# A hybrid attention and mixture-of-experts step: the last stage with two plain gathers, sums on TensorE and statistics on ScalarE, and attention probabilities divided before they are turned

## The chip, the core and the metric

The kernel runs on one core of one Trainium2 chip. A core has TensorE (PE in the rows; its weight loads are PEld), VectorE (DVE), ScalarE (ACT), GpSimd (POOL) and SyncE (SP), each with an instruction stream of its own that runs in order, and 16 DMA engines. SBUF is the working memory; PSUM takes TensorE's results, and DVE and ACT read it. The engines wait for each other through semaphores. The metric is the time of one execution in microseconds, and every time below is in microseconds unless another unit stands with it.

## The reference

One layer over a prompt of 2048 tokens and a sample of 64, in float32. What matters here, cut to its core:

```python
p = jnp.exp(logits - m)                                     # windowed attention, 8 heads of 64
probs = p / (jnp.sum(p, -1, keepdims=True) + jnp.exp(sink - m))
out = jnp.einsum('bckgqs,bcskd->bcqkgd', probs, v)
...
mix = jnp.concatenate([attn, conv], -1) @ w_out
x = layer_norm(ALPHA * x + (1 + g1) * mix, ln1_g, ln1_b)
h2 = x * (1 + sc2) + sh2
ff = hier_moe(h2, ...)          # top-2 of 16 experts: each token gets the sum of two experts' rows
x = layer_norm(ALPHA * x + (1 + g2) * ff, ln2_g, ln2_b)     # the last stage
```

`conv` is a gated depthwise convolution with 31 taps. The layer norms run over 1024 channels.

## The kernel before

Tokens stand in 17 tiles: tile 0 is the sample with 64 rows, tiles 1 to 16 are 128 prompt tokens each. The program has stages with barriers between them. The change touches two.

`mix` (about 60 to 862 us) is attention, convolution and the first layer norm. Its loop runs a pipeline by hand: in iteration i each engine works on tile i (j0: input projection), i-1 (j1: scores, probabilities, convolution taps), i-2 (j2: output projection) and i-3 (j3: layer norm, router). The order on each engine is the order of the code in its `step`; nothing is scheduled. Places that matter:

- ACT makes `probs` = exp(scores) for 8 heads with row sums `den` (L1076). TensorE transposes pairs of heads (L1394, the step "p"), ACT copies them out as `pT` (L1105), and TensorE multiplies them with the values into the bank "pv" (L1584). After that TensorE transposes the gate ("u") and the next input tile ("x"), ACT casts the latter to `hT_hi` (L1122), and DVE takes the remainder `hT_lo` (L1299).
- DVE takes `rden`, the reciprocal of `den` (L1272), among its taps. `spread` lets TensorE spread `rden` over partitions into a PSUM bank "r" (L1464); ACT copies it to `o_norm` (L1129), and in the next iteration DVE multiplies the values by it (L1229). ACT casts the result to `mixT_hi` (L1014), and GpSimd takes the remainder `mixT_lo` (L909).
- Ahead of that multiplication DVE computes the convolution norm's statistics and its shift (L1226), for which ACT waits before it makes `y_tok` (L1006). ACT's next instruction is the cast to `mixT_hi`.
- Transposes share two PSUM banks in the order of the list `TURNS`, and `before` finds what a bank held last.

`finish` (from about 1403 us to the end) is the last stage. For each tile GpSimd issues two indirect gathers of 128 rows of 4 KB from `expert_rows`: the first plain (L2270), the second, after the first has landed, added to it by the DMA (L2274). DVE multiplies the sum by a gate row (L2329). TensorE adds it to the residual `x1` in PSUM with an identity matrix (L2377, L2379). DVE takes statistics (L2337 to L2342), GpSimd the power -1/2 (L2280), DVE a shift (L2347), ACT normalises out of PSUM into `y_rows` (L2317), DVE multiplies by the gain (L2352) and adds the left half of the offset (L2354), GpSimd the right half (L2287), and SP stores the tile (L2258).

## Time and profile before

| | us |
|---|---|
| median of 3 runs | 1526.51 (1523.59 to 1528.07) |
| the profiled execution's own time | 1528.06 |
| its span, first to last instruction | 1526.3 |
| PE, DVE, ACT, POOL busy | 1302.6, 1269.0, 777.7, 703.2 |

The profiled execution's time is 1.8 us more than its span, and 1.55 us above the median of the runs. A busy sum covers stages with different limits, so the table does not say what one stage is worth; the rows below are taken stage by stage.

### The profile page before, as it was taken

What the parts mean: (1) busy time and instruction counts of PE and PEld (TensorE: products, weight loads), DVE (VectorE), ACT (ScalarE), POOL (GpSimd) and SP (SyncE); (2) the same over time, 40 slices, a digit from 0 to 9 for tenths busy, and PEclk for the clock granted to TensorE, in tenths of its full rate; (3) what the DMA queues carried; (4) which work ended last, traced back from release to release, by engine and by line L of the source; (5) the groups of instructions that cost most, each with busy time, mean ns of one, the idle gap of its engine ahead of it and who ended that gap; (6) DMA issues with size and microseconds to landing.
All of it is one profiled execution on the core that took longest, in us unless ns stands there. A gap on an engine that the chain in (4) does not pass through costs nothing. (4 is left out here: it accounts for less than half of the span.)

```text
span 1526.3 us, 25848 instructions
## 1 busy us (share of the span) xinstructions
PE 1302.6 (85%) x8231; PEld 721.1 (47%) x8231; DVE 1269.0 (83%) x3124; ACT 777.7 (51%) x1327; POOL 703.2 (46%) x530
## 2 busy tenths in 40 slices
PE   5488899999999999999996537999999999996665
PEld 3345455555555555555554323444444444442221
DVE  2527799999999999999998487999999999993688
ACT  2412244334444444334444206898988888884122
POOL 0112256676776766677765422222222222211786
PEclk9789999999999999999998768999999999998798
DMA  9965431111111101111111195659993554222896
GB/s 310 300 211 178 156 122 50 56 42 56 56 56 56 56 29 42 56 43 56 42 48 42 69 330 187 248 202 331 338 383 107 191 186 149 107 109 87 211 253 199
DMA packets 106688, 219.40 MB, mean 144 GB/s; under 512 B 11796, under 2 KB 71000, under 8 KB 104547
## 3 DMA queue, kind: packets, MB, share of 16 engines
q1 hardware_dynamic: 82662, 141.23, 27.3%
q0 software_dynamic: 11808, 43.00, 10.0%
q10 hardware_dynamic: 12125, 34.01, 5.7%
q8 instruction: 50, 0.82, 0.2%
q14 instruction: 43, 0.35, 0.1%
HBM read 166.68 MB, written 51.56 MB: 143 GB/s over the span
## 5 line engine op out<-in xcount | busy, mean ns | idle before, releaser
L1159 DVE SCALAR_TENSOR_TENSOR y_sum<-uT,w_dw_cols,y_sum 128x128 f32<-128x128 f32 (+1 forms) x1780 | 461.7, 343 | 0.0
L2107 DVE SCALAR_TENSOR_TENSOR w_gate_up_lo<-w_gate_up_ring,w_gate_up_hi 128x2048 f16<-128x2048 f16 x96 | 219.5, 2288 | 35.8 <-ACT w_gate_up_hi L2029 35.3
L2029 ACT ACTIVATE w_gate_up_hi<-w_gate_up_ring 128x2048 f16 x96 | 182.8, 1906 | 53.9 <-issue 52.8
L1401 PE MATMUL bank<-w_in_hi,hT_hi 128*128 128x512 f16 (+3 forms) x544 | 194.3, 357 | 10.6 <-ACT late L998 9.6
L2010 POOL COPY slot_index<-slot_token 128x1 int32 (+1 forms) x48 | 57.9, 1205 | 309.9 <-PE eturn L2171 305.5
L1401 PE MATMUL bank<-w_in_lo,hT_hi 128*128 128x512 f16 (+3 forms) x544 | 194.2, 357 | 0.0
L1401 PE MATMUL bank<-w_in_hi,hT_lo 128*128 128x512 f16 (+3 forms) x544 | 194.0, 357 | 0.0
L2150 PE MATMUL ps_up<-w_gate_up_hi,slot_rowsT_hi 128*128 128x512 f16 x384 | 147.2, 383 | 26.2 <-DVE slot_rowsT_lo L2132 26.0
L2150 PE MATMUL ps_up<-w_gate_up_lo,slot_rowsT_hi 128*128 128x512 f16 x384 | 146.8, 382 | 0.0
L2150 PE MATMUL ps_up<-w_gate_up_hi,slot_rowsT_lo 128*128 128x512 f16 x384 | 146.6, 382 | 0.0
L2138 DVE SCALAR_TENSOR_TENSOR w_down_lo<-w_down_ring,w_down_hi 128x2048 f16<-128x2048 f16 x48 | 109.6, 2284 | 4.1 <-ACT w_down_hi L2083 3.8
L1401 PE MATMUL bank<-w_out_hi,mixT_hi 128*128 128x512 f16 (+1 forms) x272 | 103.1, 379 | 2.1 <-DVE mixT_lo L1358 2.1
L1401 PE MATMUL bank<-w_out_hi,mixT_lo 128*128 128x512 f16 (+1 forms) x272 | 103.1, 379 | 0.0
L1401 PE MATMUL bank<-w_out_lo,mixT_hi 128*128 128x512 f16 (+1 forms) x272 | 103.1, 379 | 0.0
L1129 ACT COPY o_norm<-turn 128x512 f32<-128x512 f32 (+1 forms) x17 | 9.8, 574 | 175.1 <-PE turn L1464 175.1
L2083 ACT ACTIVATE w_down_hi<-w_down_ring 128x2048 f16 x48 | 91.8, 1913 | 7.1 <-issue 4.0
L1105 ACT COPY pT<-turn 128x512 f32<-128x512 f32 x60 | 33.8, 587 | 102.4 <-PE turn L1394 102.4
L1401 PEld LDWEIGHTS bank<-w_in_hi,hT_hi 128*128 128x128 f16 (+1 forms) x544 | 54.4, 100 | 61.6 <-issue 16.7
L1401 PEld LDWEIGHTS bank<-w_in_hi,hT_lo 128*128 128x128 f16 (+1 forms) x544 | 54.3, 100 | 50.6 <-issue 1.5
L2150 PE MATMUL ps_out<-w_down_hi,actT_hi 128*128 128x512 f16 x192 | 73.5, 383 | 2.7 <-DVE actT_lo L2114 2.7
L1401 PEld LDWEIGHTS bank<-w_in_lo,hT_hi 128*128 128x128 f16 (+1 forms) x544 | 54.3, 100 | 45.4 <-issue 1.4
L2379 PE MATMUL ps_v<-expert_pick,ident 128*128 128x512 f32 (+1 forms) x68 | 41.8, 701 | 37.2 <-DVE expert_pick L2329 37.2
(302 smaller groups left out, 2873.2 us busy)
## 6 DMA issues: line engine op xcount, KB each, us to landing
expert_rows<-out_rows ACTq DMA_DIRECT2D x48, 512.0 KB, 3.1
late<-in_w_ada SPq DMA_DIRECT2D x22, 1024.0 KB, 7.3
w_gate_up_ring<-in_w_gate SPq DMA_DIRECT2D x16, 1024.0 KB, 8.7
w_gate_up_ring<-in_w_up SPq DMA_DIRECT2D x16, 1024.0 KB, 11.6
w_down_ring<-in_w_down SPq DMA_DIRECT2D x16, 1024.0 KB, 12.3
x_h<-in_x_prompt SPq DMA_DIRECT2D x16, 512.0 KB
x_res<-in_x_prompt SPq DMA_DIRECT2D x16, 512.0 KB, 3.5
hidden<-late SPq DMA_DIRECT2D x16, 512.0 KB, 2.6
```

The source lines that it names most:

```text
L1105: last = act.copy(pT[:, f % 2].rearrange("p h k q -> p (h k) q"), w[:, :, :])
L1129: act.copy(o_norm[:, :, :n], turn_bank("r", 0)[:, :, :n]).then_inc(r_copied, 1)
L1159: dve.scalar_tensor_tensor(total, u, w, y_sum[:, c, :n], ALU.mult, ALU.add).then_inc(taps_done, 1)
L1401: mm = pe.matmul(out, x[xp][:, k, :n], w[wp][:, k, cols], start=(k == 0 and wp == xp), stop=(k == KD - 1 and xp == 1))
L2010: pool.tensor_copy(index[:, c:c + 1], K["slot_token"][:, tile_at(j)]).then_inc(index_ready, 1)
L2029: act.activation(gate_up_parts[0][:, at, k:k + KD // 2, :, :].rearrange("p k a n -> p (k a n)"), w_gate_up[:, bass.ds(b, 1), k:k + KD // 2 ...
L2083: act.activation(down_parts[0][:, c, :, :].rearrange("p k n -> p (k n)"), w_down[:, bass.ds(b, 1), :, :].rearrange("p b k n -> p (b k n)") ...
L2107: dve.scalar_tensor_tensor(flat[1], w_gate_up[:, bass.ds(b, 1), k, :, :].rearrange("p b k a n -> p (b k a n)"), W_SCALE, flat[0], ALU.mult ...
L2138: dve.scalar_tensor_tensor(flat[1], w_down[:, bass.ds(b, 1), :, :].rearrange("p b k n -> p (b k n)"), W_SCALE, flat[0], ALU.mult, ALU.subt ...
L2150: mm = pe.matmul(out, x, w, start=(k == 0 and xp == wp), stop=(k == blocks - 1 and xp == 1))
L2379: pe.matmul(ps_v[b][h][:n, :], ident[:n, :n], picked[:n, pb, cols], start=False, stop=True).then_inc(added, 1)
```

## The change

In `mix`, `spread`, its bank "r", ACT's copy and DVE's multiplication are gone. After DVE's reciprocal, ACT multiplies each head's probabilities by it in place, 8 instructions, and TensorE's transposes of the probabilities wait for that instead of for the exponentials. ACT casts `mixT_hi` straight from the bank "pv" (`values_in`), and DVE, not GpSimd, takes the remainder `mixT_lo` from there.

In `finish`, both gathers are plain and independent, into a ring of 5 pairs. TensorE sums each pair into PSUM (`sums`), DVE multiplies by the gate row out of PSUM, and TensorE adds the residual (`residual`, one tile behind). ACT copies the result to SBUF with its row sum, makes the negative mean and squares the centred rows with their row sum. DVE adds epsilon, GpSimd takes the power -1/2, and DVE makes the output in two passes over 1024 columns. The ring of output tiles grows from 3 to 5.

```diff
 TURNS = [...
-         ("p", 0, 1), ("p", 1, 1), ("p", 2, 1), ("p", 3, 1), ("u", 0, 0), ("x", 0, -1), ("x", 1, -1), ("r", 0, 1)]
+         ("p", 0, 1), ("p", 1, 1), ("p", 2, 1), ("p", 3, 1), ("u", 0, 0), ("x", 0, -1), ("x", 1, -1)]
...
# mix, GpSimd
-                        pool.wait_ge(oT_hi_ready, count(1, j, 1))
-                        pool.tensor_tensor(mixT[1][:, 0:4, :n], o_norm[:, :, :n], mixT[0][:, 0:4, :n], ALU.subtract).then_inc(oT_ready, 1)
...
# mix, ScalarE
-                        act.wait_ge(o_ready, count(1, j, 1))
+                        act.wait_ge(pv_done, count(4, j, 4))
...
-                        act.copy(mixT[0][:, 0:4, :n], o_norm[:, :, :n]).then_inc(oT_hi_ready, 1)
+                        act.copy(mixT[0][:, 0:4, :n], values_in(n)).then_inc(oT_hi_ready, 1)
...
+                        act.wait_ge(rden_ready, count(1, j, 1))
+                        for h in range(HEADS):
+                            act.activation(probs[:n, h, lo:hi], probs[:n, h, lo:hi], ACT.Copy, scale=rden[:n, h:h + 1]).then_inc(norm_ready, 1)
                         for f in range(4):
                             act.wait_ge(p_turned, count(4, j, f + 1))
...
-                        act.wait_ge(r_turned, count(1, j, 1))
-                        act.copy(o_norm[:, :, :n], turn_bank("r", 0)[:, :, :n]).then_inc(r_copied, 1)
...
# mix, VectorE
-                        dve.wait_ge(r_copied, count(1, j, 1))
-                        dve.wait_ge(pv_done, count(4, j, 4))
-                        dve.tensor_tensor(o_norm[:, :, :n], OB["pv"][:].rearrange("p (g q) -> p g q", g=GROUP)[:, :, :n], o_norm[:, :, :n],
-                                          ALU.mult).then_inc(o_ready, 1)
+                        dve.wait_ge(oT_hi_ready, count(1, j, 1))
+                        dve.tensor_tensor(mixT[1][:, 0:4, :n], values_in(n), mixT[0][:, 0:4, :n], ALU.subtract).then_inc(oT_ready, 1)
...
# mix, TensorE
-                            pe.wait_ge(probs_ready, count(8, j, 2 * f + 2))
+                            pe.wait_ge(norm_ready, count(8, j, 2 * f + 2))
                             turn_in(i, "p", f, [(2 * e + kt, probs[:n, 2 * f + e, kt * P:kt * P + nk], n, nk)
...
-                    if j1 is not None:
-                        spread(i, j1)
...
-PICK_RING, Y_RING, SUM_RING = 7, 3, 4
+PICK_RING, Y_RING = 5, 5
...
# finish, GpSimd
+                def pick(t):
+                    b = t % PICK_RING
+                    if t >= PICK_RING:
+                        pool.wait_ge(summed, 2 * (t - PICK_RING) + 2)
+                    for s in range(2):
+                        pool.indirect_dma_start(out=picked[:, b, s, :], out_offset=None, in_=expert_rows[:, :],
+                                                in_offset=bass.IndirectOffsetOnAxis(ap=K["pair_slot"][:, t, s:s + 1], axis=0)).then_inc(both_picked[b], 16)
+                for t in range(PICK_RING - 1):
+                    pick(t)
                 for t in range(TILES):
+                    if t + PICK_RING - 1 < TILES:
+                        pick(t + PICK_RING - 1)
+                    pool.wait_ge(eps_added, t + 1)
+                    pool.tensor_tensor(small[:n, b, 4:5], small[:n, b, 3:4], mhalf[:n, :], ALU.pow).then_inc(rstd_ready, 1)
...
# finish, ScalarE, for each tile
+                    act.wait_ge(added, 2 * t + 2)
...
+                    act.activation(y[:n, yb, :], ps_v[t % 2][:n, :], ACT.Copy, accum_out=small[:n, b, 0:1]).then_inc(copied, 1)
+                    act.wait_ge(copied, t + 1)
+                    act.activation(small[:n, b, 1:2], small[:n, b, 0:1], ACT.Copy, scale=-1.0 / D).then_inc(mean_ready, 1)
...
+                    act.activation(square[:n, :], y[:n, yb, :], ACT.Square, bias=small[:n, b, 1:2], accum_out=small[:n, b, 2:3]).then_inc(squared, 1)
...
# finish, VectorE
+                        dve.wait_ge(summed, 2 * t + h + 1)
...
+                        dve.tensor_tensor(gated_rows[:n, t % 2, cols], ps_s[t % 2][:n, cols], rows[:n, 0 if t == 0 else 1, cols], ALU.mult).then_inc(gated, 1)
+                def variance(t):
+                    dve.wait_ge(squared, t + 1)
+                    dve.tensor_scalar(small[:n, b, 3:4], small[:n, b, 2:3], D * EPS_SCALED, None, ALU.add).then_inc(eps_added, 1)
+                def norm(t):
+                    dve.scalar_tensor_tensor(y[:n, yb, :], y[:n, yb, :], small[:n, b, 1:2], rows[:n, 2, :], ALU.add, ALU.mult).then_inc(gained, 1)
+                    dve.wait_ge(rstd_ready, t + 1)
+                    dve.wait_ge(gained, t + 1)
+                    dve.scalar_tensor_tensor(y[:n, yb, :], y[:n, yb, :], small[:n, b, 4:5], rows[:n, 3, :], ALU.mult, ALU.add).then_inc(offset_added, 1)
+                for t in range(TILES + 2):
+                    if t < TILES:
+                        gate(t)
+                    if t >= 2:
+                        variance(t - 2)
+                        norm(t - 2)
...
# finish, TensorE: sums(t) waits for both gathers, residual(t) for the gated rows
+                        for s in range(2):
+                            mm = pe.matmul(ps_s[t % 2][:n, cols], ident[:n, :n], picked[:n, b, s, cols], start=(s == 0), stop=(s == 1))
+                        mm.then_inc(summed, 1)
...
+                        pe.matmul(ps_v[t % 2][:n, cols], ident[:n, :n], x1[:n, cols], start=True, stop=False)
+                        pe.wait_ge(gated, 2 * t + h + 1)
+                        pe.matmul(ps_v[t % 2][:n, cols], ident[:n, :n], gated_rows[:n, t % 2, cols], start=False, stop=True).then_inc(added, 1)
+                for t in range(TILES + 1):
+                    if t < TILES:
+                        sums(t)
+                    if t >= 1:
+                        residual(t - 1)
```

Three places show how instructions move. On ScalarE, in one steady iteration of `mix`, before (`late` holds the residual and router tiles, `turn` the transposed blocks):

```order
L1083 ACTIVATE gate<-bank 128x512
L1090 COPY late<-turn 128x512 x2
L1105 COPY pT<-turn 128x512 x4
L1112 ACTIVATE uT<-turn 128x4x128
L1122 CAST hT_hi<-turn 128x512 x2
L1129 COPY o_norm<-turn 128x512
```

The same place on ScalarE in the changed kernel:

```order
L1084 ACTIVATE gate<-bank 128x512
L1091 COPY late<-turn 128x512 x2
L1098 ACTIVATE probs<-probs,rden 128x256 x8
L1110 COPY pT<-turn 128x512 x4
L1117 ACTIVATE uT<-turn 128x4x128
L1127 CAST hT_hi<-turn 128x512 x2
```

Eight scalings now stand ahead of the four copies to `pT`, and the copy to `o_norm` after the casts is gone. On VectorE, in the last stage, one steady tile before (`expert_pick` holds the gathered rows, `final_rows` the gate, gain and offset rows):

```order
L2337 BN_STATS f_stat<-ps_v 128x6 x2
L2340 BN_AGGR f_aggr<-f_stat 128x2
L2342 TENSOR_SCALAR f_small<-f_aggr 128x1
L2329 TENSOR_TENSOR expert_pick<-expert_pick,final_rows 128x512 x2
L2347 SCALAR_TENSOR_TENSOR f_small<-f_aggr,f_small 128x1
L2352 TENSOR_TENSOR y_rows<-y_rows,final_rows 128x1024
L2354 TENSOR_TENSOR y_rows<-y_rows,final_rows 128x512
```

And one steady tile on VectorE in the changed kernel, twice over:

```order
L2290 TENSOR_TENSOR gated_rows<-ps_s,final_rows 128x512 x2
L2295 TENSOR_SCALAR f_small<-f_small 128x1
L2299 SCALAR_TENSOR_TENSOR y_rows<-y_rows,f_small,final_rows 128x1024
L2302 SCALAR_TENSOR_TENSOR y_rows<-y_rows,f_small,final_rows 128x1024
L2290 TENSOR_TENSOR gated_rows<-ps_s,final_rows 128x512 x2
```

The nine instructions become five: the statistics are gone, and the first pass over the output tile stands directly ahead of the second. On TensorE, in the last stage, one tile before is two products of `x1` and two of the gathered rows; in the changed kernel it is this (`ps_s` takes the sums, `ps_v` the residual):

```order
L2321 MATMUL ps_s<-expert_pick,ident 128x512 x4
L2332 MATMUL ps_v<-w_gate_up_ring,ident 128x512
L2334 MATMUL ps_v<-gated_rows,ident 128x512
L2332 MATMUL ps_v<-w_gate_up_ring,ident 128x512
L2334 MATMUL ps_v<-gated_rows,ident 128x512
```

Four more products stand ahead of the four that were there, and the sums are of the tile after the one whose residual follows.

## Rows read from the trace of the kernel before

**Rows 1.** Busy time by stretch: us, then PE, PEld, DVE, ACT, POOL, clock, DMA share, GB/s.

```profile
150.00:880.00 730.00, 671.64 (x4789) 385.23 (x4781) 647.86 (x2310) 294.64 (x739) 475.20 (x340) 0.97 0.18 60
1390.00:1527.00 137.00, 80.73 (x160) 29.48 (x157) 93.82 (x157) 29.71 (x42) 94.07 (x68) 0.83 0.76 201
```

**Rows 2.** Instructions that touch o_norm: durations min/median/max, first and last start.

```profile
L1229 DVE TENSOR_TENSOR o_norm<-bank,o_norm x16: 425/678/679, 164.0 to 808.9; 128x512 f32<-128x512 f32 x15, 128x256 f32<-128x256 f32 x1
```

**Rows 3.** Who waited for whom in one tile of mix: us in total, times, longest.

```profile
DVE hT_lo L1299 <- ACT hT_hi L1122: 1.5, 2, 1.3
...
DVE gate L1280 <- PE bank L1401: 0.7, 1, 0.7
PE bank L1401 <- ACT late L998: 0.7, 1, 0.7
...
DVE small L1240 <- POOL late L877: 0.2, 1, 0.2
...
DVE small L1215 <- PE turn L1394: 0.2, 1, 0.2
```

**Rows 4.** VectorE in that tile and the next reciprocal: start, us, what, idle before.

```profile
425.33 0.68 DVE L1229 TENSOR_TENSOR o_norm<-bank,o_norm 128x512 f32<-128x512 f32 x1
...
441.55 0.20 DVE L1272 RECIPROCAL rden<-den 128x8 f32<-128x8 f32 x1
...
452.73 0.69 DVE L1299 TENSOR_TENSOR hT_lo<-turn,hT_hi 128x512 f16<-128x512 f32 x1 [1.34 <-ACT hT_hi L1122]
...
484.32 0.20 DVE L1272 RECIPROCAL rden<-den 128x8 f32<-128x8 f32 x1
```

**Rows 5.** ScalarE in the same tile: start, us, what, idle before.

```profile
426.12 0.61 ACT L1014 CAST mixT_hi<-o_norm 128x512 f16<-128x512 f32 x1
...
435.57 0.51 ACT L1076 ACTIVATE probs<-probs,nmax 128x257 f32<-128x257 f32 x1
435.98 0.19 ACT L1076 ACTIVATION_READ_ACCUMULATOR probs<-probs,nmax 128x1 f32 x1
...
446.61 1.07 ACT L1105 COPY pT<-turn 128x512 f32<-128x512 f32 x2 [5.56 <-PE turn L1394]
```

**Rows 6.** TensorE, the spreading of the reciprocals in the same tile.

```profile
420.59 1.09 PE L1464 MATMUL turn<-ident,rden 128*64 128x128 f32 x16
```

**Rows 7.** Last stage, instructions that touch y_rows: durations min/median/max, first and last start.

```profile
L2352 DVE TENSOR_TENSOR y_rows<-y_rows,final_rows x17: 1208/1217/2284, 1430.1 to 1518.5; 128x1024 f32<-128x1024 f32 x16, 64x1024 f32<-64x1024 f32 x1
...
L2287 POOL TENSOR_TENSOR y_rows<-y_rows,final_rows x17: 1277/1307/1862, 1434.1 to 1520.9; 128x512 f32<-128x512 f32 x16, 64x512 f32<-64x512 f32 x1
```

**Rows 8.** Last stage, instructions that touch expert_pick, in the same columns.

```profile
L2329 DVE TENSOR_TENSOR expert_pick<-expert_pick,final_rows x34: 672/682/2239, 1415.4 to 1511.5; 128x512 f32<-128x512 f32 x32, 64x512 f32<-64x512 f32 x2
L2270 POOL DMA_INDIRECT expert_pick<-expert_rows,pair_slot x17: 947/977/992, 1403.9 to 1488.7; - x17
L2274 POOL DMA_INDIRECT expert_pick<-expert_rows,pair_slot x17: 1548/2658/2682, 1408.5 to 1502.2; - x17
```

**Rows 9.** Last stage, the power on GpSimd, in the same columns.

```profile
L2280 POOL TENSOR_TENSOR f_small<-f_small,mhalf x17: 549/1049/1553, 1422.8 to 1516.0; 128x1 f32<-128x1 f32 x16, 64x1 f32<-64x1 f32 x1
```

**Rows 10.** DMA queues from 1400 to 1527 us: packets, MB, share of 16 engines.

```profile
q0 software_dynamic: 4896, 17.83, 62.7%
q1 hardware_dynamic: 2384, 8.65, 16.7%
```

**Rows 11.** DMA queue of the gathers from 980 to 1390 us, in the same columns.

```profile
q0 software_dynamic: 5760, 20.97, 14.9%
```

**Rows 12.** Start of the last stage, in the columns of Rows 1.

```profile
1403.00:1415.00 12.00, 1.94 (x2) 0.29 (x2) 0.00 (x0) 0.00 (x0) 7.01 (x6) 0.50 0.60 151
```

**Rows 13.** TensorE, identity products at two granted clocks.

```profile
1403.25 1.94 PE L2377 MATMUL ps_v<-x,ident 64*64 64x512 f32 x2 [3.91 <-PEq L1963]
...
1487.62 0.59 PE L2377 MATMUL ps_v<-w_gate_up_ring,ident 128*128 128x512 f32 x1
1488.05 1.02 PE L2379 MATMUL ps_v<-expert_pick,ident 128*128 128x512 f32 x2
```

More of the change, by code:

```diff
@@ L536, in before @@
     at = [(x, y) for x, y, _ in ring].index((name, n))
+    half = at % 2
     m, c = i
     while True:
-        at -= 2
+        at -= 1
         if at < 0:
@@ L544, in before @@
                 return None
+        if at % 2 != half:
+            continue
         what, number, lag = ring[at]
@@ L635, in mix @@
         pT_ready = sem("pT_ready")
-        r_copied = sem("r_copied")
+        norm_ready = sem("probs_normed")
         oT_hi_ready = sem("oT_hi_ready")
@@ L1455, in join @@
                     pe.matmul(score[1][:n, 0, 0:NR], part_logits[:, :n], M["regroup"][:], start=True, stop=True).then_inc(logits_joined, 1)
-                def spread(i, j):
-                    n = rows_of(j)
-                    pe.wait_ge(rden_ready, count(1, j, 1))
-                    wait_bank(pe, TURNS, i, "r", 0)
-                    for g in range(GROUP):
-                        for s in range(KV):
-                            x = KV * g + s
-                            mm = pe.matmul(turn_bank("r", 0)[s * HD:(s + 1) * HD, g, :n], rden[:n, x:x + 1].to_broadcast([n, HD]),
-                                           ident[:n, :n], start=True, stop=True)
-                    mm.then_inc(r_turned, 1)
                 def turn_h2(i, j):
@@ L1550, in step @@
                         if j2 is not None:
-                            pe.wait_ge(o_ready, count(1, j2, 1))
+                            pe.wait_ge(oT_ready, count(1, j2, 1))
                         elif j1 is not None:
@@ L2277, in power @@
-                def power(t):
-                    b, n = t % SUM_RING, rows_in(t)
-                    pool.wait_ge(stats, 4 * t + 4)
-                    pool.tensor_tensor(small[:n, b, 1:2], small[:n, b, 0:1], mhalf[:n, :], ALU.pow).then_inc(rstd_ready, 1)
-                def offset(t):
-                    yb, n = t % Y_RING, rows_in(t)
-                    if t == 0:
-                        pool.wait_ge(rows_loaded, 64)
-                    pool.wait_ge(gained, t + 1)
-                    pool.tensor_tensor(y[:n, yb, 512:D], y[:n, yb, 512:D], rows[:n, 3, 512:D], ALU.add).then_inc(right_added, 1)
@@ L2307, in _ @@
-                offset(TILES - 1)
+                    if t >= PICK_RING:
[5 more added lines that the diff above has]
+                    pick(t)
@@ L2311, in _ @@
                 for t in range(TILES):
-                    b, n, yb = t % SUM_RING, rows_in(t), t % Y_RING
-                    act.wait_ge(shift_ready, t + 1)
+                    b, n, yb = t % 4, rows_in(t), t % Y_RING
+                    act.wait_ge(added, 2 * t + 2)
                     if t >= Y_RING:
                         act.wait_ge(y_stored[yb], 16 * (t // Y_RING))
-                    for h in range(2):
-                        act.activation(y[:n, yb, h * 512:(h + 1) * 512], ps_v[b][h][:n, :], ACT.Identity,
-                                       scale=small[:n, b, 1:2], bias=small[:n, b, 2:3]).then_inc(normed, 1)
+                    if t >= 4:
+                        act.wait_ge(offset_added, t - 3)
@@ new lines, in _, with sums, residual @@
+            @block.tensor
+            def _(pe):
+                def sums(t):
+                    b, n = t % PICK_RING, rows_in(t)
+                    pe.wait_ge(both_picked[b], 32 * (t // PICK_RING + 1))
+                    for h in range(2):
+                        cols = slice(h * 512, (h + 1) * 512)
+                        if t >= 2:
+                            pe.wait_ge(gated, 2 * (t - 2) + h + 1)
+                        for s in range(2):
+                            mm = pe.matmul(ps_s[t % 2][:n, cols], ident[:n, :n], picked[:n, b, s, cols], start=(s == 0), stop=(s == 1))
+                        mm.then_inc(summed, 1)
+                def residual(t):
+                    n = rows_in(t)
+                    g, x1 = x1_tile(F, W, t)
+                    pe.wait_ge(F["x1_loaded"][g], 16 * len(X1_GROUPS[g]))
+                    for h in range(2):
+                        cols = slice(h * 512, (h + 1) * 512)
+                        if t >= 2:
+                            pe.wait_ge(copied, t - 1)
+                        pe.matmul(ps_v[t % 2][:n, cols], ident[:n, :n], x1[:n, cols], start=True, stop=False)
+                        pe.wait_ge(gated, 2 * t + h + 1)
+                        pe.matmul(ps_v[t % 2][:n, cols], ident[:n, :n], gated_rows[:n, t % 2, cols], start=False, stop=True).then_inc(added, 1)
```

135 lines of the change are left out of this document (33 added, 102 removed).

## The prediction

> **What bounds the kernel now.** I read the busy time by stretch first, because a whole-program share mixes stages. The stretch from 150 to 880 us, which is `mix`, has TensorE busy 671.64 of 730 us and VectorE 647.86: two engines nearly full, so what is taken from one counts only until the other, or a loop through both, becomes the longer. The last 137 us have VectorE at 93.82, TensorE at 80.73 and the DMA engines at a share of 0.76 [rows 1].
>
> In `mix` I then took one steady tile. DVE's reciprocals stand at 441.55 and 484.32, so a tile takes 42.77 us [rows 4]. In the waits of that tile TensorE loses 0.7 to ACT's copy of the old output, and DVE loses 1.5 to the cast of x (one wait of 1.34), 0.7 to the projection, and twice 0.2 [rows 3]. TensorE is the bound: DVE's waits sum to 2.6 us.
>
> In `finish`, DVE's pass over the whole tile starts 17 times between 1430.1 and 1518.5, or every 5.53 us [rows 7]. Its own instructions swell: the gate product takes 0.68 in the median and 2.24 at most, and the second gather's issue takes 1.55 on GpSimd at the least but 2.66 in the median [rows 8]. The DMA queues say that the accumulating gather is dear. A packet of q0 costs 0.627 x 127 x 16 / 4896 = 0.26 us here [rows 10], but 0.149 x 410 x 16 / 5760 = 0.17 us where all gathers are plain [rows 11]. With 288 such packets and 140 of q1 (0.142 us each) a tile now needs 5.9 us of 16 DMA engines. So DMA and DVE bound the stage together.
>
> **`finish`, step by step.** *DMA.* With two plain gathers a tile needs (288 x 0.17 + 140 x 0.142) / 16 = 4.3 us, if the plain price holds here; at today's price it would stay at 5.9.
>
> *VectorE.* The new loop is two gate products out of PSUM, the epsilon, a first pass, a wait for the power, a second pass. A product of 512 columns from PSUM takes 0.68 [rows 2], the epsilon I take at 0.1, a pass over 1024 columns 1.22 [rows 7]. The power takes 0.55 at its shortest and 1.05 in the median [rows 9]. It reads SBUF while the first pass runs with two SBUF operands, so I expect it to start when that pass ends and to cost 0.55; hidden beneath the pass it would cost nothing, and in full 1.05. Sum: 1.36 + 0.1 + 1.22 + 0.55 + 1.22 = 4.45 us a tile, between 3.9 and 4.95.
>
> *GpSimd.* Two plain issues of 0.98 [rows 8], gaps of about 0.3 (my estimate from issues of 0.98 that follow each other every 1.3) and the power give 3.1 us. If DVE's second pass stretches one issue by 1.1, as 2.66 against 1.55 suggests, it is 4.2; if both, 5.3. The offset additions of 1.3 leave [rows 7]. I take 4.2, which 4.45 covers. By that rule GpSimd would need 3.1 and the sum would not move, only the chance of the first rival; the stretched 2.66 in the row speaks against it, so I keep 4.2.
>
> *TensorE.* Eight products a tile instead of four. At full clock one starts 0.43 after another (1487.62, 1488.05), two end within 1.02; at the half clock two take 1.94 [rows 13]. So 3.44 us a tile, covered by 4.45, but 6.9 at the half clock, covered by nothing.
>
> *ScalarE.* Two passes over 1024 columns and a small one. Twice the 0.61 of 512 columns is 1.2; two of these, two accumulator reads of 0.19 and the small one [rows 5] make about 3.0 a tile, covered. DVE asks for the result two iterations later.
>
> *Start.* The first gather is issued at 1403.9, and the second, which waits for it, at 1408.5 [rows 8]: 4.6 us to land. The second plain one is issued some 1.3 behind, so the pair is there at about 1409.8 instead of 1415.4. The clock then is 0.50 [rows 12], so a group of four products takes about 3.4. TensorE's order is sums 0, sums 1, residual 0, sums 2, residual 1: it ends at 1409.8 + 5 x 3.4 = 1426.8. ACT's 3.0 puts the epsilon of tile 1 at 1429.8. Thirteen loops of 4.45 lead to tile 14 at 1487.7; tiles 14 to 16 need 3.1 each, without gate products of their own behind them: 1497.0. Today the last GpSimd addition starts at 1520.9 and ends some 1.8 later, 3.6 before the span's end [rows 7]. So the end is at 1500.6, and the stage gives back 25.7 us of the span of 1526.3.
>
> **`mix`, step by step.** *Off TensorE:* the 16 spreading products take 1.09 [rows 6]. ACT no longer waits behind them before it copies the old output, so the 0.7 goes too [rows 3]. TensorE alone would need 42.77 - 1.8 = 41.0.
>
> *Onto VectorE:* the multiplication (0.68) becomes a subtraction out of PSUM, like `hT_lo` (0.69) [rows 4]: nothing. But it now waits for ACT's cast, which starts at 426.12 behind `y_tok` and takes 0.61, while the multiplication started at 425.33 [rows 4, 5]. DVE stalls 426.73 - 425.33 = 1.40 us in every tile, and score rounds, taps and the reciprocal are queued behind it. This is the wait that the diff does not show.
>
> *Onto ScalarE:* eight scalings of 256 columns. An exponential of 257 lets the next instruction begin after 0.41 and takes 0.51 [rows 5]; so 7 x 0.41 + 0.50 = 3.4 behind the reciprocal. Today ACT idles 5.56 there before the first `pT` copy at 446.61 [rows 5], so alone it is free. Yet a loop closes: reciprocal, scalings, `pT` copies, TensorE's values, transposes of u and x, cast, `hT_lo`. From the first `pT` copy to `hT_lo` it takes 452.73 - 446.61 = 6.12. So `hT_lo` cannot start before 0.20 + 3.4 + 6.12 = 9.7 behind the reciprocal; DVE's own work between is 11.18 - 1.34 - 0.7 = 9.1. From `hT_lo` to the next reciprocal it is 484.32 - 452.73 = 31.6, less the two waits of 0.2, plus the 1.40: 32.6. The loop is 9.7 + 32.6 = 42.3 us against 42.77, or 0.47 less.
>
> *Off GpSimd:* one remainder of about 1.2 before the next x is modulated; it makes up for part of DVE's delay in the chain through the residual, and I count nothing.
>
> DVE's multiplication starts 16 times from 164.0 to 808.9 [rows 2], so 15 periods give 7 us. In the last iterations, where VectorE alone is busy, the stall costs perhaps 1 and the missing spread returns it.
>
> **Sum.** 25.7 + 7 = 32.7 from the profiled execution's own 1528.06 gives 1495. That execution is 1.55 above the median of the runs; I leave the forecast where it is.
>
> **The rivals.** *First, the last stage stays at some 5.3 us a tile*, because GpSimd's two issues are both stretched or the gathers keep part of today's packet price. 14 x 0.85 = 12 us are lost: 1507. For it speaks the spread of the issue times [rows 8]; against it, plain issues that never exceeded 0.99.
>
> *Second, `mix` gains more*: the scalings or the stall are shorter and DVE's own sum rules, 42.77 - 2.6 + 0.2 + 1.4 = 41.8, one us less a tile: 1487; without any stall TensorE's 41.0 gives 1476.
>
> *Third, slower:* in `mix` the scalings land on the period in full, because TensorE reaches the probabilities before they are scaled and nothing else fills it. Then a tile costs 3.4 + 1.4 - 1.8 = 3.0 more, 45 us in 15 tiles: 1528.06 - 25.7 + 45 = 1547. It decides from 1.7 us a tile on, where it has eaten the last stage's gain. The 5.1 us from the reciprocal at 441.55 to the first copy at 446.61 speak against it [rows 4, 5].
>
> *Fourth, TensorE at its half clock throughout the last stage:* 1409.8 + 17 x 6.9 + 3.0 + 3.1 + 3.6 ends at 1536.8, 10.5 later than now; with the 7 of `mix`, 1531.6. The granted clock is 0.50 at the start [rows 12], but 0.83 over the stage with half of the products [rows 1]. The Trainium skill (TensorE: Matmul & The Clock Gate, Part 1) says that the throttled state is the default and that activity lifts it. By that rule twice the products hold the full clock better, and the trace agrees.
>
> **How the numbers follow.** Forecast 0.52 (1487 to 1500), first rival 0.20, second 0.13, third 0.05, fourth 0.04; 0.06 lie between 1511 and 1522, where the gathers bound the stage nearly as now. A change within 0.3% (4.6 us) cannot be told from none. Faster by more: 0.52 + 0.20 + 0.13 + 0.06 = 0.91; within: 0.04; slower: 0.05. The range of 1481 to 1511 leaves out the far end of the second rival, the third, the fourth and the rest.
>
> **What the profile after would show.** In `finish`: the second passes 4.4 apart; the power ending about 0.55 after the first pass; DMA share near 0.9 with q0 packets near 0.17 us. In `mix`: reciprocals 42.3 apart, a wait of about 1.4 on DVE before `mixT_lo` on the cast, no wait on ACT's copy of the output, ACT's scalings done 3.6 behind the reciprocal and TensorE waiting for `pT`. I am wrong if the passes stand over 5 us apart, if TensorE's clock is low in the last stage, or if the reciprocals stand over 42.8 apart.

## The result, and the profile after

The changed kernel took **1542.99 us** in the median of 4 runs (1541.61 to 1545.06), the kernel before 1525.05 on the same chip (1522.24 to 1528.07). The ratio is 1.0124, with an interval of 1.0106 to 1.0143. A gain of 33 us was forecast, to 1495.0, and a loss was measured; the time lies outside the range.

The busy time by stretch, in the columns of [rows 1], for `mix`, for the last stage, and for ten of its tiles:

```profile
150.00:880.00 730.00, 657.84 (x4465) 371.54 (x4463) 642.58 (x2300) 338.08 (x846) 456.48 (x315) 0.96 0.18 60
1390.00:1540.00 150.00, 126.15 (x289) 53.31 (x287) 69.44 (x87) 48.42 (x94) 70.61 (x51) 0.91 0.53 184
1440.00:1500.00 60.00, 60.00 (x142) 26.52 (x141) 34.91 (x45) 21.43 (x42) 38.69 (x27) 1.00 0.68 233
```

In the last stage VectorE fell from 93.82 to 69.44, as meant, but TensorE rose from 80.73 to 126.15, and between 1440 and 1500 us it is busy for all 60.00 at a granted clock of 1.00. The time went there. The profile page's chain of the work that ended last and one of its costliest groups say the same:

```profile
PE 8%; DMA 0%; issue 0%; POOL 0%; POOLq 0%; ACT 0%; DVE 0%
...
L2290 DVE TENSOR_TENSOR gated_rows<-ps_s,final_rows 128x512 f32<-128x512 f32 (+1 forms) x34 | 23.5, 691 | 66.0 <-PE ps_s L2321 66.0
```

TensorE is the whole end of the chain, and VectorE idles 66.0 us ahead of its gate products, for TensorE's sums. One tile on TensorE in order of time (start, us, what):

```profile
1465.60 3.60 PE L2321 MATMUL ps_s<-expert_pick,ident 128*128 128x512 f32 x8
1469.04 1.02 PE L2332 MATMUL ps_v<-w_down_ring,ident 128*128 128x512 f32 x2
1469.89 1.02 PE L2334 MATMUL ps_v<-gated_rows,ident 128*128 128x512 f32 x2
1470.75 1.02 PE L2332 MATMUL ps_v<-w_down_ring,ident 128*128 128x512 f32 x2
1471.61 1.02 PE L2334 MATMUL ps_v<-gated_rows,ident 128*128 128x512 f32 x2
1472.47 1.02 PE L2321 MATMUL ps_s<-expert_pick,ident 128*128 128x512 f32 x2
```

From 1465.60 to 1472.47 TensorE works for 6.87 us without a gap, and the records count 8 + 2 + 2 + 2 + 2 = 16, where the program has 8 products. So **one float32 product of 128x512 leaves two records, 0.43 apart: 0.86 us, not 0.43**. The counts show it, in the changed kernel (68 products of the program) and in the one before (34):

```profile
L2321 PE MATMUL ps_s<-expert_pick,ident x136: 592/592/1222, 1408.4 to 1523.5; 128*128 128x512 f32 x128, 64*64 64x512 f32 x8
```

```profile
L2379 PE MATMUL ps_v<-expert_pick,ident x68: 592/592/1222, 1416.1 to 1513.9; 128*128 128x512 f32 x64, 64*64 64x512 f32 x4
```

The half clock ended 12 records into the stage, within the second tile's sums, so it isn't the cause (columns of [rows 1]):

```profile
1398.35:1418.83 20.48, 10.43 (x12) 3.17 (x13) 1.37 (x2) 1.06 (x1) 9.40 (x10) 0.50 0.75 271
1418.83:1534.88 116.05, 112.17 (x261) 48.59 (x259) 64.01 (x82) 43.50 (x85) 60.64 (x41) 1.00 0.52 177
```

The other engines in that tile, and the next second pass:

```profile
1469.24 0.69 DVE L2290 TENSOR_TENSOR gated_rows<-ps_s,final_rows 128x512 f32<-128x512 f32 x1 [1.02 <-PE ps_s L2321]
1469.84 0.14 DVE L2295 TENSOR_SCALAR f_small<-f_small 128x1 f32<-128x1 f32 x1
1469.90 1.28 DVE L2299 SCALAR_TENSOR_TENSOR y_rows<-y_rows,f_small,final_rows 128x1024 f32<-128x1024 f32 x1
1470.08 1.52 POOL L2257 TENSOR_TENSOR f_small<-f_small,mhalf 128x1 f32<-128x1 f32 x1 [1.90 <-DVE f_small L2295]
1471.63 1.28 DVE L2302 SCALAR_TENSOR_TENSOR y_rows<-y_rows,f_small,final_rows 128x1024 f32<-128x1024 f32 x1 [0.45 <-POOL f_small L2257]
1471.79 2.00 POOL L2247 DMA_INDIRECT expert_pick<-expert_rows,pair_slot  x1 [0.19 <-issue]
1474.09 0.94 POOL L2247 DMA_INDIRECT expert_pick<-expert_rows,pair_slot  x1 [0.30 <-issue]
...
1478.51 1.28 DVE L2302 SCALAR_TENSOR_TENSOR y_rows<-y_rows,f_small,final_rows 128x1024 f32<-128x1024 f32 x1 [0.46 <-POOL f_small L2257]
```

VectorE's work is as forecast: 2 x 0.69 + 0.14 + 1.28 + 0.45 of wait + 1.28 = 4.53 us against 4.45. It waits 1.47 and 1.02 for sums in every tile, and the second passes stand 6.88 apart.

In `mix` the reciprocals stand 42.74 us apart (442.34 and 485.08, L1268), against 42.77 before [rows 4]. The waits of one tile, in the columns of [rows 3]:

```profile
ACT late L1048 <- DVE small L1247: 2.2, 1, 2.2
POOL late L898 <- ACT late L1048: 1.8, 1, 1.8
PE turn L1386 <- POOL late L900: 1.8, 1, 1.8
DVE hT_lo L1295 <- ACT hT_hi L1127: 1.5, 2, 1.3
...
DVE mixT_lo L1226 <- ACT mixT_hi L1015: 1.3, 1, 1.3
```

VectorE's stall for the cast is there, 1.3 as forecast, and TensorE's 0.7 for ACT's old output is gone. In its place **TensorE waits 1.8 us for GpSimd** (L900), which it did not before. The chain behind the stall, in order of time:

```profile
469.30 0.69 DVE L1226 TENSOR_TENSOR mixT_lo<-bank,mixT_hi 128x512 f16<-128x512 f32 x1 [1.32 <-ACT mixT_hi L1015]
...
475.56 0.15 DVE L1247 SCALAR_TENSOR_TENSOR small<-small 128x1 f32<-128x1 f32 x1
475.75 1.24 ACT L1048 ACTIVATE late<-late,small 128x1024 f32<-128x1024 f32 x1 [2.01 <-DVE small L1247]
...
477.07 2.36 POOL L898 TENSOR_TENSOR late<-late,rows 128x1024 f32<-128x1024 f32 x1 [1.82 <-ACT late L1048]
479.51 2.36 POOL L900 TENSOR_TENSOR late<-late,rows 128x1024 f32<-128x1024 f32 x1
...
481.92 1.10 PE L1386 MATMUL turn<-ident,late 128*128 128x128 f32 x8 [1.67 <-POOL late L900]
```

Behind the stalled remainder VectorE takes the residual's statistics and shift, ACT normalises, GpSimd makes `h2` in two passes, and TensorE, in order, stands until `h2` may be transposed. What it saved (1.8) it waits here. How much of that wait goes back to the stall, the run with the cast first below tells.

### The profile page after: what moved, and what is told of

It reads as the page before. It is cut to its first block and busy times, and to the rows that moved or that the text cites. A ratio compares the mean times of both kernels' runs of the same rounds, so it can differ in the third digit from the quotient of the medians.

```text
span 1539.9 us, 25627 instructions
## 1 busy us (share of the span) xinstructions
PE 1334.1 (87%) x8095; PEld 733.2 (48%) x8095; DVE 1241.7 (81%) x3055; ACT 842.7 (55%) x1498; POOL 659.8 (43%) x497
## 5 line engine op out<-in xcount | busy, mean ns | idle before, releaser
L999 ACT COPY late<-bank 128x512 f32<-128x512 f32 (+1 forms) x30 | 17.6, 586 | 134.7 <-PE bank L1393 134.7
L2321 PE MATMUL ps_s<-expert_pick,ident 128*128 128x512 f32 (+1 forms) x136 | 66.4, 635 | 12.1 <-DMA expert_pick<-expert_rows,pair_slot 12.1
L2290 DVE TENSOR_TENSOR gated_rows<-ps_s,final_rows 128x512 f32<-128x512 f32 (+1 forms) x34 | 23.5, 691 | 66.0 <-PE ps_s L2321 66.0
```

Source lines behind the costliest of these rows:

```text
L2290: dve.tensor_tensor(gated_rows[:n, t % 2, cols], ps_s[t % 2][:n, cols], rows[:n, 0 if t == 0 else 1, cols], ALU.mult).then_inc(gated, 1)
L2321: mm = pe.matmul(ps_s[t % 2][:n, cols], ident[:n, :n], picked[:n, b, s, cols], start=(s == 0), stop=(s == 1))
```

## The experiments

The first four ask which half carries the loss, and by what.

**The changed `mix` alone**: the `finish` of before with the `mix` of after.

> The changed mix with the last stage of before. Theory (the last stage alone carries the loss, mix gives nothing): a tile of mix stays at 42.7 us, from one reciprocal to the next, the last stage at 5.53 us a tile, and the time is that of before within 3 us (1522 to 1528). Rival A, the prediction's own mix step: 0.47 us off each of 15 tiles, 1518. Rival B, the changed mix is itself slower and part of the +18 us is its own: above 1530.

Measured: 1527.03 us, ratio 1.0021 (1.0007 to 1.0035), 42.72 us a tile. The theory holds, with a small loss of its own (4.0 us by the medians, 1527.03 against 1523.05), looked for below. The forecast's gain of 7 is not there.

**The changed last stage alone**: the `mix` of before with the `finish` of after.

> The mix of before with the changed last stage. Theory (TensorE bounds the last stage: eight products a tile, each of two recorded matmuls of 0.43, so 6.87 us a tile): second passes 6.87 us apart, 1541 to 1546, as the whole change. Rival A (the loss is in mix): 1525 or less. Rival B (the two halves of the change disturb each other): neither this kernel nor the other half alone shows the loss.

Measured: 1541.08 us, ratio 1.0116 (1.0101 to 1.0132), with second passes 6.85 to 6.88 us apart up to the last two tiles. The theory holds: the last stage carries the loss.

**Without `x1`**: two of TensorE's eight products are left out.

```diff
-                        pe.matmul(ps_v[t % 2][:n, cols], ident[:n, :n], x1[:n, cols], start=True, stop=False)
...
-                        pe.matmul(ps_v[t % 2][:n, cols], ident[:n, :n], gated_rows[:n, t % 2, cols], start=False, stop=True).then_inc(added, 1)
+                        pe.matmul(ps_v[t % 2][:n, cols], ident[:n, :n], gated_rows[:n, t % 2, cols], start=True, stop=True).then_inc(added, 1)
```

> The whole change without the two products of x1 in the residual, so the output lacks x1; everything else stays, gathers, passes and power included. Theory (TensorE's eight products of 0.86 us set the tile): six products, 5.15 us a tile instead of 6.87, so 17 x 1.72 = 29 us less, about 1514. Rival A (gathers, their issue on GpSimd or the loop through ScalarE's statistics set 6.87): the tile stays at 6.8 to 6.9, 1541 or a little less. Rival B (TensorE is only the next of two limits near each other): a tile between 5.3 and 6.8.

Measured: 1516.88 us, ratio 0.9958 (0.9943 to 0.9974). Two successive second passes, at 1460.45 and 1465.61, are 5.16 apart: two products fewer took 1.72 us off a tile, so each costs 0.86. The theory holds, with the time 3 us above the 1514 expected.

**With four products**: besides, TensorE sums one gathered row instead of two.

```diff
-                        for s in range(2):
-                            mm = pe.matmul(ps_s[t % 2][:n, cols], ident[:n, :n], picked[:n, b, s, cols], start=(s == 0), stop=(s == 1))
+                        mm = pe.matmul(ps_s[t % 2][:n, cols], ident[:n, :n], picked[:n, b, 1, cols], start=True, stop=True)
```

> As the kernel without the products of x1, and TensorE also sums only the second gathered row of each pair, so the output lacks x1 and the first row; both gathers are still made. TensorE now needs four products, 3.43 us a tile. It asks what lies beneath TensorE's limit. In the kernel without x1 GpSimd shows no gap over 0.30 in a tile of 5.15: gather issues of 1.99 and 0.94, the power 1.53, three gaps of 0.68 in sum. Theory (GpSimd is a second limit at the same height): the tile stays at 5.1 to 5.2 and the time at 1514 to 1518. Rival A (VectorE's loop as the prediction worked it out, with the measured 0.69, 0.14, 1.28, a wait of 0.45, 1.28): 4.5 to 4.7 a tile, 1506 to 1509. Rival B (the DMA engines at 4.3 with latency): below 4.5.

Measured: 1504.60 us, ratio 0.9873 (0.9843 to 0.9904). Its second passes:

```profile
L2302 DVE SCALAR_TENSOR_TENSOR y_rows<-y_rows,f_small,final_rows x17: 1277/1285/1286, 1423.0 to 1496.3; 128x1024 f32<-128x1024 f32 x16, 64x1024 f32<-64x1024 f32 x1
```

(1496.3 - 1423.0) / 16 = 4.58 us a tile: by that mean rival A, with the time 1.4 us below its range. The theory that GpSimd is a second limit at 5.15 fell. But the mean hides two kinds of tile. Of its sixteen steps seven take 4.18 to 4.26, seven take 4.71 to 6.77, and the last two 2.98. A short one, on VectorE and GpSimd in order of time:

```profile
1461.41 1.28 DVE L2302 SCALAR_TENSOR_TENSOR y_rows<-y_rows,f_small,final_rows 128x1024 f32<-128x1024 f32 x1 [0.46 <-POOL f_small L2257]
1461.57 1.99 POOL L2247 DMA_INDIRECT expert_pick<-expert_rows,pair_slot  x1 [0.19 <-PE ps_s L2320]
1463.86 0.94 POOL L2247 DMA_INDIRECT expert_pick<-expert_rows,pair_slot  x1 [0.30 <-issue]
1464.83 0.73 POOL L2257 TENSOR_TENSOR f_small<-f_small,mhalf 128x1 f32<-128x1 f32 x1
1465.60 1.28 DVE L2302 SCALAR_TENSOR_TENSOR y_rows<-y_rows,f_small,final_rows 128x1024 f32<-128x1024 f32 x1 [0.45 <-POOL f_small L2257]
```

So VectorE's loop takes some 4.19 us where nothing else holds it up. GpSimd's two issues and power fill the same 4.19 here, but two of the seven tiles, with no gather left to issue and GpSimd idle for 2.7 us of each, take 4.18 as well. The longer steps are tiles for which VectorE waits for the sums and TensorE for gathers; TensorE waits for gathers ten times in the stage, 26.6 us with the 11.2 at the start. The power takes 0.73 to 0.80 in five of the shorter tiles instead of 1.53: there it starts late in the first pass, and either way it ends some 0.42 behind that pass. A stretched instruction is no fixed cost.

**The cast first**: the changed `mix` with ACT's cast ahead of `y_tok`, and the last stage of before.

```diff
+                        act.wait_ge(pv_done, count(4, j, 4))
...
+                        act.copy(mixT[0][:, 0:4, :n], values_in(n)).then_inc(oT_hi_ready, 1)
                         act.wait_ge(y_shift_ready, count(1, j, 1))
...
                         act.activation(y_tok[:n, :].rearrange("p (c q) -> p c q", c=CB), turn_bank("y", 0)[:n, :, :], ACT.Identity,
                                        scale=y_small[:n, 1:2], bias=y_small[:n, 2:3]).then_inc(y_normed, 1)
...
-                        act.wait_ge(pv_done, count(4, j, 4))
...
-                        act.copy(mixT[0][:, 0:4, :n], values_in(n)).then_inc(oT_hi_ready, 1)
```

> The changed mix with the last stage of before, and in mix ScalarE's cast to mixT_hi put ahead of its y_tok instead of behind it. Theory (what TensorE saves is lost since VectorE waits 1.3 us a tile for that cast, is late with the residual's statistics, and so ScalarE, GpSimd and at last TensorE's transposes of h2, which wait 1.8 us): VectorE's wait for the cast is gone, TensorE's wait for h2 shrinks below 0.6, a tile takes 41.0 to 41.7 us instead of 42.7, and the time falls to 1502 to 1510. Rival A (the wait for h2 comes from something else): a tile stays at 42.5 to 42.8 and the time at 1522 to 1528. Rival B (y_tok, now 0.6 us later, delays the transposes of y, the tanh and the convolution's casts, on which TensorE waits in their place): 1525 to 1535. Rival C, the prediction's own mix step (the loop through the scalings binds at 42.3 with the stall, some 40.9 without): 1497 to 1503.

Measured: 1513.27 us, ratio 0.9931 (0.9918 to 0.9945). VectorE in one tile, and two of that tile's waits:

```profile
439.32 0.19 DVE L1266 RECIPROCAL rden<-den 128x8 f32<-128x8 f32 x1
464.87 0.68 DVE L1224 TENSOR_TENSOR mixT_lo<-bank,mixT_hi 128x512 f16<-128x512 f32 x1
480.94 0.20 DVE L1266 RECIPROCAL rden<-den 128x8 f32<-128x8 f32 x1
```

```profile
ACT late L1046 <- DVE small L1245: 1.0, 1, 1.0
PE turn L1384 <- POOL late L900: 0.7, 1, 0.7
```

The remainder starts without a wait, TensorE's wait for `h2` falls from 1.8 to 0.7, and a tile from 42.74 to 41.62 us: both by 1.1. So 1.1 of the 1.8 went back to the stall; where the other 0.7 comes from stays open. The theory's tile is met, its bound of 0.6 for the wait is not, and the time came out 3 us above its range; the fill, looked at in the next runs, accounts for it.

**Scalings by pairs**: the same, with ACT's scalings alternated with the copies to `pT`.

```diff
-                        for h in range(HEADS):
-                            act.activation(probs[:n, h, lo:hi], probs[:n, h, lo:hi], ACT.Copy, scale=rden[:n, h:h + 1]).then_inc(norm_ready, 1)
                         for f in range(4):
+                            for h in (range(0, 4) if f == 0 else range(2 * f + 2, 2 * f + 4) if f < 3 else ()):
+                                act.activation(probs[:n, h, lo:hi], probs[:n, h, lo:hi], ACT.Copy, scale=rden[:n, h:h + 1]).then_inc(norm_ready, 1)
```

> The changed mix with the cast put first and the last stage of before; besides, ScalarE makes four scalings, then alternates one copy to pT with two scalings, in place of all eight ahead of the four copies. Theory (the scalings are covered in steady tiles, and cost only where the pipeline fills, in the first two tiles): a steady tile stays at 41.5 to 41.7 us, the fill gives back 1 to 3 us, 1510 to 1513 against 1513.3 for the kernel with the cast first alone. Rival A (the scalings still stand in the loop that sets the tile): 40.8 to 41.3, 1502 to 1509. Rival B (later copies reach TensorE later): above 41.8, 1516 or more.

Measured: 1510.95 us, ratio 0.9916 (0.9891 to 0.9941), not told apart from the kernel without the pairs by the time. The trace tells more: the third reciprocal stands at 226.56 us instead of 231.63, but a steady tile takes 41.94 instead of 41.62. So the scalings cost time where the pipeline fills, as the theory has it (5.1 us rather than 1 to 3), but the steady tile is in rival B's range: alternating costs 0.3 there.

**Pairs in the first two tiles only.**

```diff
+                        for h in range(HEADS if j[1] >= 2 else 0):
...
+                            for h in (() if j[1] >= 2 or f == 3 else range(0, 4) if f == 0 else range(2 * f + 2, 2 * f + 4)):
```

> The changed mix with the cast put first and the last stage of before; the scalings are alternated with the copies to pT in the first two tiles only, and stand all eight ahead of the copies from the third on. Theory (alternating shortened the fill, third reciprocal at 226.56 us against 231.63, but lengthened the steady tile from 41.62 to 41.94): both gains together, third reciprocal at 226 to 228, a tile of 41.6, 1506 to 1510, some 5 us less than with the cast first alone. Rival A (the fill came out shorter by chance of the granted clock): third reciprocal at 230 or later, 1511 to 1515.

Measured: 1507.22 us, ratio 0.9890 (0.9872 to 0.9907); a steady tile takes 41.62. The stretch from the second reciprocal to the third, in the columns of [rows 1], first with the changed `mix` alone, then here:

```profile
188.78:232.08 43.30, 38.97 (x333) 22.53 (x334) 39.51 (x145) 19.06 (x53) 21.88 (x17) 0.96 0.40 130
```

```profile
182.49:223.34 40.85, 37.92 (x333) 21.57 (x334) 40.00 (x145) 18.99 (x53) 21.86 (x17) 1.00 0.44 138
```

The stretch took 42.2 to 43.3 us in the profiled execution of every kernel with the changed `mix` and no pairs, 40.8 to 40.9 with pairs, and 41.1 with the `mix` of before. The granted clock is part of it, 0.96 against 1.00 here, but not all (rival A): at 1.00 too the stretch took 42.16 without pairs, in the kernel without `x1`. The third reciprocal by itself tells little: it stands at 223.34, ahead of the theory's 226 to 228, since the first one stood at 135.73 instead of 139.07. From the first to the third it took 90.8 to 92.9 us without pairs, 87.4 to 89.6 with them, and 87.2 with the `mix` of before. That is the small loss of the changed `mix`: alone it loses 92.86 - 87.22 = 5.6 us there, and its later tiles give 1.4 back. In the fill the scalings, 3.30 us a tile, are not covered.

The rest is about the last stage.

**The second gather added by the DMA again**, with the new statistics and passes.

> The whole change, but the second gather is added to the first by the DMA again, as before, and VectorE multiplies by the gate out of SBUF; statistics on ScalarE and the two passes stay. TensorE needs four products, 3.43 us a tile. Theory (the accumulating gather bounds the last stage of before by its DMA): 5.4 to 5.9 us a tile as before, 1524 to 1534. Rival A (VectorE's instructions were the bound of before): 4.6 to 5.0 a tile, 1508 to 1516. Rival B (GpSimd, whose added gather takes 1.55 to 2.66 and whose power 1.53): up to 6.3 a tile, 1540.

Measured: 1622.07 us, ratio 1.0636 (1.0598 to 1.0674), 11.8 us a tile, which none of the three expected. VectorE waits 146.8 us for gathers in all. With a ring of five, GpSimd issues the adding gather of tile t+2 behind the power of tile t-1, and the power of tile t needs VectorE to have passed the gate product of tile t+2. So the 7.2 us to land stood in every tile. The edit made a wait of its own and says nothing of the DMA's limit.

**The same with a ring of seven**, the adding gather issued two tiles earlier.

```diff
-PICK_RING, Y_RING = 5, 5
+PICK_RING, Y_RING = 7, 5
```

> As the kernel whose second gather is added by the DMA, with a ring of seven slots instead of five and the adding gather issued two tiles earlier, as far ahead as before, so that its 7.2 us to land no longer stand between a tile's issue and its gate product. Theory (the adding gather bounds the last stage by its DMA): 5.4 to 5.9 us a tile, 1524 to 1534. Rival A (VectorE's instructions bound the stage of before, and with the two passes they are fewer): 4.5 to 5.0 a tile, 1510 to 1518. Rival B (the wait for the landing remains): above 7 a tile, 1550 or more.

Measured: 1510.18 us, ratio 0.9907 (0.9887 to 0.9927):

```profile
L2321 DVE SCALAR_TENSOR_TENSOR y_rows<-y_rows,f_small,final_rows x17: 1275/1285/1286, 1432.6 to 1508.2; 128x1024 f32<-128x1024 f32 x16, 64x1024 f32<-64x1024 f32 x1
```

(1508.2 - 1432.6) / 16 = 4.73 us a tile against 5.53 before [rows 7], with the same two gathers. The numbers are rival A's, and the DMA did not set the 5.53. That VectorE's instructions alone did is not shown: GpSimd's additions of 1.3 us left with them, and in the kernel before GpSimd is as full as VectorE. One tile there, from one pass over the whole tile to the next, 6.43 us:

```profile
1455.68 1.22 DVE L2352 TENSOR_TENSOR y_rows<-y_rows,final_rows 128x1024 f32<-128x1024 f32 x1
1455.71 2.68 POOL L2274 DMA_INDIRECT expert_pick<-expert_rows,pair_slot  x1 [0.19 <-issue]
1458.69 0.96 POOL L2270 DMA_INDIRECT expert_pick<-expert_rows,pair_slot  x1 [0.31 <-issue]
1459.29 2.82 DVE L2329 TENSOR_TENSOR expert_pick<-expert_pick,final_rows 128x512 f32<-128x512 f32 x2
1459.68 1.28 POOL L2287 TENSOR_TENSOR y_rows<-y_rows,final_rows 128x512 f32<-128x512 f32 x1
1460.90 1.04 POOL L2280 TENSOR_TENSOR f_small<-f_small,mhalf 128x1 f32<-128x1 f32 x1
1462.11 1.21 DVE L2352 TENSOR_TENSOR y_rows<-y_rows,final_rows 128x1024 f32<-128x1024 f32 x1
```

GpSimd stands still for 0.5 us around its issues, VectorE not at all, and VectorE's two gate products, 1.28 in the tile ahead, take 2.82 beside GpSimd's addition and power. Which of the two engines bounded that stage no run here separates.

**Sums on TensorE in even tiles, adding gathers in odd ones**, the epsilon ahead of the gate products, on the `mix` with the cast first.

```diff
+GATHER_ADDED = range(1, TILES, 2)
...
-                    if t < TILES:
+                    if t < TILES and t not in GATHER_ADDED:
                         sums(t)
...
+                    if t >= 2:
+                        variance(t - 2)
                     if t < TILES:
                         gate(t)
                     if t >= 2:
-                        variance(t - 2)
                         norm(t - 2)
```

> The changed mix with the cast put first; in the last stage the even tiles sum their pair on TensorE (eight products) and the odd ones take the adding gather (four), statistics on ScalarE and two passes stay, and VectorE adds epsilon ahead of the gate products instead of behind them, so that GpSimd's power no longer runs beside the first pass. Theory (TensorE, 9 x 6.87 and 8 x 3.43 us, is the bound): 5.2 to 5.4 us a tile on average against 5.53, and 1503 to 1511 against 1513.3 for the cast first with the last stage of before. Rival A (GpSimd's longer issue of the adding gather, or the DMA's 5.9 on odd tiles, holds the rest up): 5.6 to 6.2 a tile, 1514 to 1525. Rival B (the epsilon placed ahead makes VectorE wait for ScalarE's squares): 6 or more, above 1520.

Measured: 1523.49 us, ratio 0.9991 (0.9977 to 1.0005), 6.4 us a tile, above the theory. VectorE waits 38.0 us in all for gathers, some 6 us in an odd tile, because they are issued too late, and 10.5 us for ScalarE's squares: mostly rival A's wait, with a part of rival B's. One part of it did what it should: with the epsilon ahead of the gate products the power takes 0.56.

**The same with a ring of six**, and pairs in the fill.

> The mix with the cast first and scalings by pairs in the first two tiles; the last stage that alternates (even tiles summed on TensorE, odd tiles by the adding gather, epsilon ahead of the gate products) with a ring of six, so that the adding gather is issued a tile earlier. Theory (in the ring of five the odd tiles waited 6 us for a gather issued too late; without that, TensorE's 5.25 us a tile is the bound): 5.2 to 5.5 a tile, 1496 to 1504, faster than both kernels and than the same mix with the last stage of before. Rival A (waits for the adding gather remain): 5.8 to 6.5 a tile, 1509 to 1521.

Measured: 1499.84 us, ratio 0.9842 (0.9822 to 0.9862), (1494.4 - 1413.0) / 16 = 5.1 us a tile, with TensorE busy for 50.00 of 50 us. The time is the theory's, the tile just below its 5.2 to 5.5: this split is TensorE-bound at the mean of 6.87 and 3.43.

**The two better halves**: the `mix` with the cast first and pairs in the fill, and the last stage with adding gathers in a ring of seven.

> The two better halves together: the mix with the cast first and scalings by pairs in the first two tiles, and the last stage in which the second gather is added by the DMA far enough ahead, with statistics on ScalarE and two passes. Theory (the halves add up; with the other mix this last stage ran at 4.73 us a tile between second passes, with the DMA engines at 0.99): a tile of mix 41.6, one of the last stage 4.7, 1488 to 1494, faster than the stage that alternates (1499.8). Rival (the adding gathers, started some 20 us earlier beside other transfers, or at another granted clock, run at 5.5 a tile): 1502 to 1508.

Measured: **1489.67 us** against 1522.79, ratio 0.9774 (0.9757 to 0.9791), the fastest here. Its second passes, (1485.7 - 1411.3) / 16 = 4.65 us apart, and 50 us of the stage in the columns of [rows 1]:

```profile
L2321 DVE SCALAR_TENSOR_TENSOR y_rows<-y_rows,f_small,final_rows x17: 1277/1285/1286, 1411.3 to 1485.7; 128x1024 f32<-128x1024 f32 x16, 64x1024 f32<-64x1024 f32 x1
```

```profile
1420.00:1470.00 50.00, 37.82 (x83) 14.78 (x82) 38.18 (x51) 27.59 (x55) 44.29 (x30) 1.00 1.04 304
```

The theory holds, and the halves add up: 0.9890 for `mix`, and 0.9907 against 1.0021 for the last stage, multiply to 0.9777. The mean again hides a slower middle, 4.65 to 5.16 us a step, where the DMA share is 1.04 and VectorE waits for gathers in most tiles:

```profile
DVE gated_rows L2309 <- DMA expert_pick<-expert_rows,pair_slot: 6.0, 9, 0.9
```

So the gathers, or their issue on GpSimd, look like the next limit; that is read from the waits and not tested.

## Why the prediction was wrong

**The step that failed: "So 3.44 us a tile, covered by 4.45".** The term took eight program products at 0.43, the step between two records of [rows 13]. A product is two records, so the term was half its size: 6.87 us, and TensorE, not VectorE, bounds the stage. The count that would have told it stood in the trace before: 68 records of L2379 for 17 tiles of two products; in [rows 13] the "x2" of 1.94 us is one product of 64 rows at the half clock, not two. The fourth rival had a TensorE-bound stage of 6.9 us and 1531.6, but by the half clock; the trace shows 1.00 there.

With TensorE at 3.43 us, the size that the prediction gave it, the kernel took 1504.6. So 38.4 of the 48.0 us between forecast and result are this term. `mix` makes 11.0: 7 forecast as gain, 4.0 measured as loss. All other terms together came out 1.4 us shorter than forecast, in part by luck, as the next paragraph shows.

**The other terms of the last stage held, one by luck.** VectorE's loop was forecast at 4.45. With TensorE out of the way the mean is 4.58, but the loop itself takes 4.19: the sum adds whole durations, where in the trace an instruction starts 0.07 or 0.08 before the one ahead of it ends. The mean came near the forecast because late gathers lengthen other tiles and the last two are short. GpSimd's 4.2 was right too, and so as long as that loop. The lock step between first pass and power: the power ended 0.42 after the pass, 0.55 forecast. The plain packet: 49.1% of 60 us x 16 engines over 2589 packets is 0.182 us, 0.17 forecast:

```profile
q0 software_dynamic: 2589, 9.43, 49.1%
```

ScalarE's statistics were covered. GpSimd's gather issue is stretched when it starts beside the second pass, 2.00 against 0.94. The Trainium skill (SBUF — State Buffer, "Who interferes with whom") has a two-input VectorE instruction hold up a GpSimd instruction that reads SBUF, not one that only writes it. The power agrees with it (1.52 beside a pass, 0.56 away from it). The prediction took the issue for a writer, but the program gives it its row numbers from `pair_slot`, a tile in SBUF, so the 2.00 need not speak against the rule; whether that read is what is held up, no run here shows.

**"So DMA and DVE bound the stage together"** was not borne out for the DMA, and left GpSimd out. The share of 0.76 to 0.97 looked like a limit, but with VectorE's and GpSimd's work reduced the same gathers ran at 4.73 and 4.65 us a tile, below the 5.9 that their price was said to need: a packet of q0 cost 0.23 us there (78.0% of 50 us x 16 engines over 2729 packets) against 0.26 [rows 10].

**In `mix` the pieces were right and the sum was not.** The stall is 1.32 (1.40 forecast), the scalings 3.30 (3.4), TensorE's waits behind the spread are gone, and the loop through the scalings doesn't bind. "Off GpSimd: ... I count nothing" is the step that failed in this half: the prediction followed the stall to the reciprocal, 42.3 us a tile, but not to the shift of the residual behind it, on which ACT, GpSimd and TensorE hang one after another. Taking the stall away gave 1.1 us a tile back. The loss at the fill was not considered; that is where the third rival, scalings on the path, came true, for two tiles instead of all: 5.6 us, of which the scalings by pairs gave 5.0 back.

The granted clock over the last stage rose from 0.83 [rows 1] to 0.91, a mean of its two levels: 0.50 up to 1418.83, and 1.00 from there to 1534.88, with TensorE busy for 112.17 of 116.05 us. The Trainium skill (TensorE: Matmul & The Clock Gate, Part 1) says that activity lifts it; the trace agrees, with 1.00 in the busy stretch.

## What to carry to other kernels

Divide a busy time by the products of the program, not by the records of the trace: a duration is a price only together with the count that one line of code leaves. Follow a new stall along every chain that leaves the stalled engine until an engine that is full stands at its end, not only along the loop under study. A DMA share near 1 does not show a limit by itself: see whether the same transfers go faster when other engines' work is cut. And look at the steps behind a mean, since a mean can meet a forecast by mixing faster and slower tiles.

## What the hardware showed that was not expected

- A float32 product of 128x512 is recorded as two matmuls 0.43 us apart at the granted clock of 1.00, 0.86 us in all; two products fewer a tile saved 1.72 us.
- GpSimd's power on 128x1 takes 0.56 us away from VectorE's pass with two SBUF inputs, and 0.73 or 1.53 when it starts late or early in that pass; it then ends some 0.42 behind it. Its plain indirect gather issue takes 2.00 us when it starts 0.16 into such a pass, and 0.94 away from one.
- The price of a packet of q0, where every second gather is an adding one, is not fixed: 0.26 us before, 0.23 us in the fastest kernel, where the 16 DMA engines show a share of 1.04.
